# The first microseconds and the last norm of a two-block transformer kernel, rearranged

**Trace summary.** How to read it: one execution, slowest core, us unless ns; L and a number is a source line. 1 busy time by engine, 2 the same in 40 slices (tenths; PEclk the granted TensorE clock), 3 DMA queues, 4 the chain that set the end, 5 groups by cost and what they waited for, 6 DMA issues and landing times.

```text
span 1486.8 us, 21693 instructions
## 1 busy us (share of the span) xinstructions
PE 1434.0 (96%) x8271; PEld 1182.1 (80%) x8271; DVE 885.7 (60%) x1175; ACT 789.5 (53%) x1205; POOL 14.0 (1%) x29
## 2 busy tenths in 40 slices
PE   5999999999999999998999999999999989999996
PEld 4888788888888888886788888888888857888885
DVE  3876766665555555566665554855565556655545
ACT  5678764654346444463554443754444626545445
POOL 2000000000000000000000000000000000000000
PEclk9999999999999999999999999999999999999999
DMA  8764355655667665551366655666664513666541
GB/s 227 213 207 123 103 184 161 207 170 173 193 190 230 185 187 181 153 171 58 112 202 184 186 180 162 198 199 185 182 187 139 170 45 115 207 187 184 181 144 57
DMA packets 132766, 249.94 MB, mean 168 GB/s; under 512 B 8736, under 2 KB 16352, under 8 KB 132688
## 3 DMA queue, kind: packets, MB, share of 16 engines
q1 hardware_dynamic: 130256, 244.91, 53.9%
q0 software_dynamic: 1360, 3.70, 1.5%
q10 hardware_dynamic: 1072, 0.24, 0.1%
HBM read 247.77 MB, written 1.05 MB: 167 GB/s over the span
## 4 chain that ended last, share of the span: by engine, by line
PE 91%; DVE 3%; ACT 3%; issue 2%; ACTq 1%; DMA 0%; DVEq 0%
PE acc L2007 27%; PE acc L2009 27%; PE acc L2008 27%; PE turn L2020 5%; PE acc L2399 2%; PE turn L2069 1%; DVE w_lo L1207 1%; PE pair L2048 1%; ACT w_hi L634 1%; PE pair L2463 0%; ACTq L731 0%; PE pair L2042 0%; PE turn L2125 0%; DMA raw<-in_phi_v_pos 0%; ACT xs L646 0%
## 5 line engine op out<-in xcount | busy, mean ns | idle before, releaser
L1207 DVE TENSOR_TENSOR w_lo<-stage,w_hi 128x1024 fp32r<-128x1024 f32 (+2 forms) x480 | 563.6, 1184 | 413.1 <-ACT w_hi L634 408.4
L634 ACT ACTIVATE w_hi<-stage 128x1024 fp32r<-128x1024 f32 (+2 forms) x480 | 487.0, 1028 | 461.2 <-PE acc L2009 454.6
L2007 PE MATMUL acc<-w_hi,x_hi 128*128 128x512 f32 (+2 forms) x1296 | 512.9, 396 | 7.2 <-DVE w_lo L1207 4.6
L2009 PE MATMUL acc<-w_hi,x_lo 128*128 128x512 f32 (+2 forms) x1296 | 501.2, 387 | 0.0
L2008 PE MATMUL acc<-w_lo,x_hi 128*128 128x512 f32 (+2 forms) x1296 | 501.0, 387 | 0.0
L2007 PEld LDWEIGHTS acc<-w_hi,x_hi 128*128 128x128 f32 x1296 | 244.1, 188 | 57.5 <-DVE w_lo L1207 5.1
L2009 PEld LDWEIGHTS acc<-w_hi,x_lo 128*128 128x128 f32 x1296 | 243.9, 188 | 50.9
L2008 PEld LDWEIGHTS acc<-w_lo,x_hi 128*128 128x128 f32 x1296 | 244.4, 189 | 46.0 <-issue 0.2
L2007 PE MATMUL acc<-w_hi,g_hi 128*128 128x512 f32 x352 | 137.9, 392 | 0.0
L2009 PE MATMUL acc<-w_hi,g_lo 128*128 128x512 f32 x352 | 137.1, 389 | 0.0
L2008 PE MATMUL acc<-w_lo,g_hi 128*128 128x512 f32 x352 | 137.0, 389 | 0.0
(11 more groups left out here) (316 smaller groups left out, 1132.7 us busy)
## 6 DMA issues: line engine op xcount, KB each, us to landing
stage<-in_ffn_w_gate_up SPq DMA_DIRECT2D x176, 512.0 KB, 3.7
stage<-in_ffn_w_down SPq DMA_DIRECT2D x88, 512.0 KB, 4.4
stage<-in_w_in SPq DMA_DIRECT2D x64, 512.0 KB, 4.2
stage<-in_w_ff SPq DMA_DIRECT2D x64, 512.0 KB, 4.3
stage<-in_w_out SPq DMA_DIRECT2D x16, 512.0 KB, 4.1
stage<-in_w_ple_gate SPq DMA_DIRECT2D x16, 512.0 KB, 4.3
stage<-in_w_lru_up SPq DMA_DIRECT2D x8, 512.0 KB, 4.1
stage<-in_w_o SPq DMA_DIRECT2D x8, 512.0 KB, 3.8
```

Of the source, the lines that this page charges most:

```text
L634: act.activation(w_hi[:, n.slot(SPLIT), 0:t, 0:w], stage[:, n.slot(STAGE), 0:t, 0:w], ACT.Copy).then_inc(hi_done, 1)
L1207: dve.tensor_tensor(w_lo[:, n.slot(SPLIT), 0:t, 0:w], stage[:, n.slot(STAGE), 0:t, 0:w], w_hi[:, n.slot(SPLIT), 0:t, 0:w].bitcast(F32), AL ...
L2007: pe.matmul(dst, xh, wh, start=kt == 0, stop=False)
L2009: mm = pe.matmul(dst, xl, wh, start=False, stop=kt == last)
```

**Old kernel.**

- time, median of 3 runs: 1489.56 us (1488.89 to 1490.79)
- the profiled execution's own time: 1488.6 us
- its span: 1486.8 us
- TensorE (PE) busy: 1434.0 us, 96%
- weight loads (PEld) busy: 1182.1 us, 80%
- VectorE (DVE) busy: 885.7 us, 60%
- ScalarE (ACT) busy: 789.5 us, 53%
- mean granted TensorE clock: 0.995
- HBM traffic: 167 GB/s over the span
- share of the chain that ended last: PE 91%, DVE 3%, ACT 3%

**Reference program.**

```python
# first_block
xn = rmsnorm(h, norm1_w[l])          # h is x, 256 x 1024
proj = xn @ w_in[l]                  # "ks", "q", "kw", ... are column groups of it
...
# second_block, for each of its two layers
    h = h + jnp.square(...)          # (further parts left out)
    e = _rms_norm(p[i] @ w_ple[i], ple_norm[i])
    h = h + jax.nn.sigmoid(h @ w_ple_gate[i]) * e
return _rms_norm(h, final_norm)      # h * rsqrt(mean(h*h) + EPS) * final_norm
```

**Modification.** The tables are split: the identity and EPS (`C_EARLY` columns) come first, the rest after the weights of "ks" and "q". x comes as two column halves instead of two row tiles, and SyncE no longer waits before the first weights. The loads of 18 small vectors, two tap tables, sinks and positions of the later blocks (22 loads in all) go from ScalarE's queue to SyncE's. The vector norm1 gets a semaphore and a turn of its own; the other eight are turned inside "ks". Rows are turned in four steps as before, now with 16 throwaway transposes of the identity ahead of them and 8 behind them. The splits of "ks" stand between the splits of the rows. For the last norm, `h` times the norm's weights is made ahead of the root, by pieces; the squares are taken by pieces of 512, 256 and 256 columns; a root of a constant comes ahead of them; and after the reciprocal VectorE scales one row tile and ScalarE the other.

```diff
 
...
-STATS = dict(rstd=0, attn=TT, ple=2 * TT, e=4 * TT, half=5 * TT, q=7 * TT, conv=8 * TT, warm=9 * TT)
...
-C_ID, C_M1, C_M2, C_ROPE, C_ROPEC, C_CMASK, C_ROWOK, C_INV, C_SEL, C_SELM, C_EPS, C_END = np.cumsum(
-    [0, P, S, S, TT * 2 * ROT, 2 * ROT, TT * NCMP, TT, HALF, HEADS * NCMP, HEADS, 1]).tolist()
+STATS = dict(rstd=0, attn=TT, ple=2 * TT, e=4 * TT, half=5 * TT, q=7 * TT, conv=8 * TT, warm=9 * TT, last=10 * TT)
+C_STATS = 13 * TT
+
+
+C_ID, C_EPS, C_M1, C_M2, C_ROPE, C_ROPEC, C_CMASK, C_ROWOK, C_INV, C_SEL, C_SELM, C_END = np.cumsum(
+    [0, P, 1, S, S, TT * 2 * ROT, 2 * ROT, TT * NCMP, TT, HALF, HEADS * NCMP, HEADS]).tolist()
+C_EARLY = C_M1
...
+            def vector_rows(dst, row, v, done):
+                sp.dma_start(dst[row:row + v.shape[-1] // P, :], v.rearrange("(r p) -> r p", p=P)).then_inc(done, 16)
+
+            def x_half(c):
+
+                cols = slice(c * COLS, (c + 1) * COLS)
+                sp.dma_start(h[:, :, cols], a["x"][0].rearrange("(t p) n -> p t n", p=P)[:, :, cols]).then_inc(s_x[c], 16)
+
...
-            sp.dma_start(ct[:, :], consts).then_inc(s_table, 16)
+            def from_in(name, units=None):
+
+                load(name, plain(phi1[name], 0, PHI) if name in phi1 else plain(win1, FIRST_COL[name], width(name)),
+                     units=units)
+
+            sp.dma_start(ct[:, 0:C_EARLY], consts[:, 0:C_EARLY]).then_inc(s_ident, 16)
+            x_half(0)
+            from_in("ks", [0])
+            x_half(1)
+            from_in("ks", range(1, U))
+            from_in("q")
+            sp.dma_start(ct[:, C_EARLY:], consts[:, C_EARLY:]).then_inc(s_table, 16)
+            for l in range(LAYERS):
+                for name, v in [("ffn1", "ffn1_norm_2"), ("mix", "mix_norm_2"), ("ffn2", "ffn2_norm_2"),
+                                ("attn", "attn_out_norm_2"), ("conv", "conv_out_norm_2"), ("conv_b", "conv_b_2"),
+                                ("ln_g", "conv_ln_g_2"), ("ln_b", "conv_ln_b_2")]:
+                    vector_rows(raw2, l * NV2 + V2[name], a[v][l], s_vecs2)
+                sp.dma_start(rawt[:, l, :], a["conv_w_2"][l].rearrange("j (r p) -> (j r) p", p=P)).then_inc(s_vecs2, 16)
+            sp.dma_start(sinks[:, :, :], a["sinks_2"].partition_broadcast(P)).then_inc(s_vecs2, 16)
             for t in range(TT):
-                sp.dma_start(h[:, t, :], a["x"][0, t * P:(t + 1) * P, :]).then_inc(s_x, 16)
-
-            sp.wait_ge(s_table, 16)
-            sp.wait_ge(s_x, 16 * TT)
-            for name in ["ks", "q", "kw", "xr0", "phi_k", "xr1", "phi_v", "yr0", "yr1", "gm0", "gm1", "gm2", "gm3"]:
-                load(name, plain(phi1[name], 0, PHI) if name in phi1 else plain(win1, FIRST_COL[name], width(name)))
+                sp.dma_start(pos_i[:, t:t + 1], a["positions_2"][0, t * P:(t + 1) * P].unsqueeze(1)).then_inc(s_vecs2, 16)
+            for name in ["kw", "xr0", "phi_k", "xr1", "phi_v", "yr0", "yr1", "gm0", "gm1", "gm2", "gm3"]:
+                from_in(name)
...
             for t in range(TT):
-                sp.wait_ge(s_result, t + 1)
+                sp.wait_ge(s_result[t], 1)
                 sp.dma_start(out[0, t * P:(t + 1) * P, :], xs[:, t, :]).then_inc(s_out, 16)
             sp.wait_ge(s_out, 16 * TT)
 
@@ -647,6 +675,14 @@
                                          accum_out=stat[:, at + t:at + t + 1])
                 if c == 1:
                     ins.then_inc(s_squares, 1)
+
+            def last_squares(cols, k):
+
+                for t in range(TT):
+                    at = STATS["last"] + k * TT + t
+                    ins = act.activation(sm2[:, t, cols], h[:, t, cols], ACT.Square, scale=1.0 / D ** 0.5,
+                                         accum_out=stat[:, at:at + 1])
+                ins.then_inc(s_last, 1)
 
             def rows_scaled(dst, src, func, at="rstd"):
 
@@ -730,7 +766,8 @@
             def vector_rows(dst, row, v, done):
                 act.dma_start(dst[row:row + v.shape[-1] // P, :], v.rearrange("(r p) -> r p", p=P)).then_inc(done, 16)
 
-            for name, v in [("norm1", a["norm1_w"][0]), ("norm2", a["norm2_w"][0]), ("conv_b", a["conv_b"][0]),
+            vector_rows(raw1, V1["norm1"], a["norm1_w"][0], s_norm)
+            for name, v in [("norm2", a["norm2_w"][0]), ("conv_b", a["conv_b"][0]),
                             ("lam", a["lru_lambda"][0])]:
                 vector_rows(raw1, V1[name], v, s_const)
             act.dma_start(raw1[V1["conv_w"]:V1["conv_w"] + TAPS1 * KD, :],
@@ -741,29 +778,27 @@
                 act.dma_start(raw1[V1["pos_" + name]:V1["pos_" + name] + KPHI, :],
                               a[f"phi_{name}_pos"][0].rearrange("(j l) d -> j (l d)", l=2)).then_inc(s_const, 16)
 
-            act.wait_ge(s_x, 16 * TT)
+            act.wait_ge(s_ident, 16)
+            act.activation(ident_r[:, :], ident, ACT.Copy)
             act.wait_ge(s_vec, 1)
-            for k in range(4):
-                turned_hi(x_hi, "norm1", k, vec1[:, V1["norm1"]:V1["norm1"] + KD])
-            split("ks")
+            gain = vec1[:, V1["norm1"]:V1["norm1"] + KD]
+            for k in (0, 1):
+                turned_hi(x_hi, "norm1", k, gain)
+            split("ks", units=range(1))
+            for k in (2, 3):
+                turned_hi(x_hi, "norm1", k, gain)
+            split("ks", units=range(1, U))
             for c in range(2):
+                act.wait_ge(s_x[c], 16)
                 half_squares(c)
             root(stat[:, 0:TT], "norm1", bias=eps)
-            for l in range(LAYERS):
-                for name, v in [("ffn1", "ffn1_norm_2"), ("mix", "mix_norm_2"), ("ffn2", "ffn2_norm_2"),
-                                ("attn", "attn_out_norm_2"), ("conv", "conv_out_norm_2"), ("conv_b", "conv_b_2"),
-                                ("ln_g", "conv_ln_g_2"), ("ln_b", "conv_ln_b_2")]:
-                    vector_rows(raw2, l * NV2 + V2[name], a[v][l], s_vecs2)
-                act.dma_start(rawt[:, l, :], a["conv_w_2"][l].rearrange("j (r p) -> (j r) p", p=P)).then_inc(s_vecs2, 16)
-            act.dma_start(sinks[:, :, :], a["sinks_2"].partition_broadcast(P)).then_inc(s_vecs2, 16)
-            for t in range(TT):
-                act.dma_start(pos_i[:, t:t + 1], a["positions_2"][0, t * P:(t + 1) * P].unsqueeze(1)).then_inc(s_vecs2, 16)
             split("q")
             act.wait_ge(s_lam, 1)
             act.activation(softp[:, 3, :], softp[:, 2, :], ACT.Exp).then_inc(s_elam, 1)
+            act.wait_ge(s_table, 16)
             for i, at in enumerate([C_M1, C_M2]):
-                act.activation(masks[:, i, :], ct[:, at:at + S], ACT.Copy)
-            act.activation(ident_r[:, :], ident, ACT.Copy).then_inc(s_masks, 1)
+                ins = act.activation(masks[:, i, :], ct[:, at:at + S], ACT.Copy)
+            ins.then_inc(s_masks, 1)
 
             def heads(b, lo, hi):
                 return lambda t: acc[b][:, t, lo:hi].rearrange("p (n d) -> p n d", d=HD)
@@ -875,7 +910,7 @@
             split("phi_k", units=range(2, 4))
             lru_rows("xr", 0)
             split("phi_k", units=[4])
-            act.wait_ge(s_vec, 4)
+            act.wait_ge(s_vec, 5)
             xr_in(0)
             split("phi_k", units=range(5, 7))
             xr_in(1)
@@ -1178,7 +1213,10 @@
                 if layer + 1 < layers:
                     split("La_up0", layer + 1, units=[0])
                 wait(act, s_h, RESIDUAL.at("Lgate", 1, layer))
-                half_squares(0)
+                if layer + 1 < layers:
+                    half_squares(0)
+                else:
+                    last_squares(slice(0, COLS), 0)
                 if layer + 1 < layers:
                     split("La_up0", layer + 1, units=[1])
                     norm_first(layer + 1)
@@ -1187,10 +1225,14 @@
                 for q in range(2):
                     cols = slice(q * HALFW, (q + 1) * HALFW)
                     act.activation(sig[:, :, cols], acc[b][:, :, cols], ACT.Sigmoid).then_inc(s_sigs, 1)
-            wait(act, s_h, RESIDUAL.at("Lgate", 3, layers - 1))
-            half_squares(1)
+            act.activation(warm, eps, ACT.Sqrt)
+            for q in range(2):
+                wait(act, s_h, RESIDUAL.at("Lgate", 2 + q, layers - 1))
+                last_squares(slice(COLS + q * HALFW, COLS + (q + 1) * HALFW), 1 + q)
             wait(act, s_sums, ROOTS.at("Lple", 2, layers - 1))
             act.activation(stat[:, 0:TT], stat[:, 0:TT], ACT.Sqrt, bias=eps).then_inc(s_roots, 1)
+            wait(act, s_rstd, RSTD.at("Lb_norm", 2, layers - 1))
+            act.activation(xs[:, 1, :], xs[:, 1, :], ACT.Copy, scale=stat[:, 1:2]).then_inc(s_result[1], 1)
 
 
         @block.vector
@@ -1355,10 +1397,16 @@
                 dve.sem_inc(s_vec, 1)
 
 
-            vector_in(0, SCORES, score_done, score_free, score, vec1[:, :], NV1)
-            for k in range(4):
-                turned_lo(x_hi, x_lo, "norm1", k, vec1[:, V1["norm1"]:V1["norm1"] + KD])
-            split("ks")
```

(93 more changed lines are left out.)

**Effect.** About level: a run takes 0.3% less time than it did.

The changed kernel took 1484.88 us (median of 11 runs, 1482.34 to 1486.99) against 1489.2 us before (11 runs, 1486.83 to 1490.79): ratio 0.997, 95% interval 0.9961 to 0.9979. The change gained 4.3 us, where 10.7 us were forecast, and the time lies above the stated range (1475 to 1483.5 us). The profiled execution is the slowest of the eleven (1486.99 us, span 1485.2 us).

A forecast was written before the change was run, and what follows sets the result against it. TensorE, busy for 96% of the span, was taken to bound the kernel. Opening 8.7 us plus end 2 us gave 10.7 us off 1489.56, so 1478.9 us, range 1475 to 1483.5.

The forecast's parts named there:

- First matmul near 12 us, 6 us gained: Opening: with identity, norm1 and half of x first, TensorE's first real matmul moves from 17.87 to about 12 us.
- Throwaway transposes save 1.5 us of slow early matmuls: Opening: the first ten matmuls run at about half pace and lose 2 us; throwaway work saves about 1.5 us.
- The wait of 1.09 us ahead of the second chunk ("q"): Opening: TensorE's idling for the low weights of "q" goes as small loads move to SyncE's queue, about 1.2 us gained.
- Sum of the opening 8.7 us: Opening: the earlier first matmul, throwaway work and removed wait for "q" together gain 8.7 us, carried through to the last matmul.
- later small loads, descriptors and readings: After the opening: these only move with the earlier opening; no gain or loss was counted for them.
- the way to the other side: Opening: throwaway transposes delay turns, and 22 small loads ahead of "kw" make TensorE wait; about 1493 us, chance of slower 0.03.
- The end, 2 us: Last norm: table load of 1.28 us hidden, two scalings in parallel gain about 1.2 us, less added costs; 2 us gained.
- this last price: End: both output DMAs start together and share the queues, which counts against the gain; no separate size given.

**Why the prediction was partly right, and what it missed.**

The main cause of the shortfall is shown: the earlier opening ran the loads of the third chunk of weights ("kw") into GpSimd's 13 replicating loads, and TensorE lost about 7 of the 9.7 us that it had gained. With nine of those 13 loads replaced by copies on chip, and nothing else altered, the changed kernel took 1477.12 us and not 1484.88; the same edit in the kernel before did nothing (1489.73 against 1489.34 us, ratio 1.0003, interval 0.9993 to 1.0013). Against the kernel before, the ratio is 0.9918 (0.9901 to 0.9934) with the copies and 0.997 (0.9961 to 0.9979) without.

- First matmul near 12 us, 6 us gained: right. It came at 11.42 us instead of 17.87, 6.45 us earlier.
- Throwaway transposes save 1.5 us of slow early matmuls: right, and somewhat more. The first to the fourteenth product matmul took 3.08 us against 5.10 before, and 4.87 us with the throwaway transposes left out. But they hold up the turns: without them the first product matmul came 0.98 us earlier. Net they are worth 0.8 us at the second chunk (a lead of 10.54 us against 9.75), and nothing in the kernel's time, which was 1483.77 us without them (ratio interval 0.9937 to 0.997, against 0.9961 to 0.9979 with them).
- The wait of 1.09 us ahead of the second chunk ("q") goes with the small loads off ScalarE's queue: right. With the new opening but those loads back on ScalarE, TensorE waited 13.1 us for "q", and the kernel took 1493.04 us, more than before.
- Sum of the opening 8.7 us: TensorE was through with "q" 9.67 us earlier, 1 us more than forecast.
- The step that failed: the prediction let everything behind the opening ("later small loads, descriptors and readings") only move with it, and put it at nothing. It did not move as one block. Of the third chunk ("kw"), the first load was asked for at 17.29 us and not at 17.84, as it now stands behind the small loads in SyncE's queue (ahead of them it was asked for at 11.05 us). GpSimd's loads start when the first weight unit is used, at 14.3 us and no longer 22.8, and so its replicating loads were asked for from 18.07 us on and not from 26.53. Before, the four loads of "kw" took 3.2 us from issue to landing; after, most of their time was spent beside replicating loads which held 71.9% of the DMA engines between 24 and 34 us while moving 0.23 MB, and landing took 19 us. TensorE idled 5.43 us, and the granted clock averaged 0.57 from 38 to 46 us: 7.1 us lost that the sum had at nothing. The prediction did name late weights behind the small loads as the way to the other side, at 1493 us and 3 in 100; the wait was real, though its cause was the replicating loads more than the small ones, and it took most of the gain, not all.
- Reordering alone did not cure it. With the loads of "kw" ahead of the small loads the kernel took 1482.56 us, as TensorE then waited 3.8 us for the small vectors; with GpSimd's loads held back until six weight units were used it took 1482.99 us, as VectorE then waited 5.88 us, by its place in the program for the weights of the head norms. Each order leaves one needed load behind the same replicating ones.
- The end, 2 us: near. From the last matmul to the end of the span it took 1.6 us less. The root starts 1.13 us sooner (the table load is hidden, two weightings of 1.29 us together fill a part of its place), the scaling takes 1.33 us less, and the outputs, which now go out together, take 0.82 us more; the prediction had named this last price without a figure.

Added up: 9.7 us in the opening less 7.1 us at "kw" plus 1.6 us at the end is 4.2 us, where 8.7 plus 2 were forecast. The medians differ by 4.3 us; that the sum fits them so well takes for granted that the falls of the clock late in the kernel cost both alike, which isn't shown.

What stays open: first, the lower clock between attention and convolution (near 683 us). It took 2.5 us of the profiled execution of the changed kernel, and 1.4 us in one of the old opening with fewer replicating loads. It appears with either opening; how often with each wasn't measured. Second, why the replicating loads were slow: with 13 of them a packet took 0.53 us on average, with four of them, no two for the same row, 0.055 us, and no run tells the number from the shared row.

**What to carry to other kernels.**

When an opening is made faster, list the DMAs of its next 50 us by queue, and ask of each what starts it: those tied to different events (a free slot, a used unit, the end of an issuing loop) close up on each other. Judge the DMA engines by busy share and GB/s together: 0.95 busy at 90 GB/s is a queue full of slow packets, and reordering only chooses who waits. Take the slow loads out before the order is tuned, here by loading a row once and copying it on chip instead of asking for it up to eight times.

**What the runs showed of the hardware.**

With 13 loads in flight that each replicate a row of 256 bytes to 128 partitions, a packet of their queue took 0.53 us on average in the changed kernel between 24 and 34 us (71.9% of 16 engines for 217 packets, 0.23 MB); those of 2 KB took 1.09 us each. With nine of the 13 made by copies it was 0.055 us (1.9% for 55 packets, 0.05 MB), and a packet of the weight queue took 0.064 us (93.1% for 2338 packets, 3.34 MB).

In the kernel before, the DMA engines were busy all the time from 34 to 38 us (share 1.02) with 27 GB/s; 82 packets of the queue of these loads held 94.1% of their time, 0.73 us each.

A DMA issue of ScalarE, usually about 0.3 us, took up to 3.88 us with the new opening and the small loads on ScalarE, beside the 13 replicating loads; ScalarE did nothing else in that time, 14.19 us in all. What stalls the issue was not tried apart.

An idle time of TensorE of 5.43 us was followed by a granted clock of 0.57 on average over the 8 us from 38 us, so that the wait of 5.43 us cost about 7 us in all.
